# A gate projection moved from the merge to the front of the kernel, row by row beside the modulation's weight stream

**Profile.** The page is one execution under the profiler, slowest core; times in us unless marked ns, Lnnn a source line. Parts: engine busy times, 40 slices in busy tenths (PEclk is TensorE's granted clock), DMA queues, the critical chain, the costliest instruction groups (busy, mean ns, idle before and its releaser), DMA issues.

```text
span 3032.1 us, 61460 instructions
## 1 busy us (share of the span) xinstructions
PE 2889.7 (95%) x24528; PEld 2748.1 (91%) x24528; DVE 2012.0 (66%) x3150; ACT 1339.9 (44%) x1891; POOL 168.9 (6%) x290
## 2 busy tenths in 40 slices
PE   1799999999999999999999999999999999999997
PEld 0699999999988888889999999888889999999997
DVE  7967988767577777785446566664666666665455
ACT  1354445444355555554345444223454444444443
POOL 0111011211000000010000000011000000000000
PEclk7899999999999999999999999999999999999999
DMA  9977577888557666675454555310445555555552
GB/s 395 308 253 223 174 236 258 281 282 279 182 159 235 209 213 214 206 248 194 180 186 141 174 167 163 98 45 5 154 151 167 180 184 189 180 181 181 189 182 97
DMA packets 407685, 586.92 MB, mean 194 GB/s; under 512 B 20417, under 2 KB 368705, under 8 KB 390017
## 3 DMA queue, kind: packets, MB, share of 16 engines
q1 hardware_dynamic: 384864, 517.28, 51.2%
q0 software_dynamic: 20480, 67.13, 6.5%
q10 hardware_dynamic: 2208, 0.66, 0.1%
HBM read 582.91 MB, written 2.10 MB: 193 GB/s over the span
## 4 chain that ended last, share of the span: by engine, by line
PE 91%; DVE 6%; DMA 1%; ACT 1%; SPq 0%; issue 0%; DVEq 0%; ACTq 0%
PE bank L469 20%; PE bank L471 20%; PE bank L470 20%; PE bank L476 16%; PE bank L477 8%; PE bank L1216 4%; DVE ring L2119 1%; DVE wlo L403 1%; DMA ring<-w_ada_turned_dram 1%; PE bank L772 1%; DMA ring<-w_in_dram 1%; DVE mats L2774 0%; PE bank L1097 0%; DVE hraw L799 0%; DVE hx L805 0%
## 5 line engine op out<-in xcount | busy, mean ns | idle before, releaser
L403 DVE TENSOR_TENSOR wlo<-ring,whi 128x1024 fp32r<-128x1024 f32 x908 | 1088.2, 1220 | 500.0 <-ACT whi L392 495.8
L392 ACT ACTIVATE whi<-ring 128x1024 fp32r<-128x1024 f32 x908 | 941.3, 1052 | 863.2 <-PE bank L471 573.1
L469 PE MATMUL bank<-hx,whi 128*128 128x256 f32 (+3 forms) x2720 | 779.1, 286 | 16.2 <-DVE wlo L403 11.7
L471 PE MATMUL bank<-hx,wlo 128*128 128x256 f32 (+3 forms) x2720 | 771.6, 284 | 0.0
L470 PE MATMUL bank<-hx,whi 128*128 128x256 f32 (+3 forms) x2720 | 771.0, 283 | 0.0
L476 PE MATMUL bank<-hx,whi 128*128 128x512 f32 x2112 | 742.6, 395 | 2.6 <-DVE wlo L403 2.1
L477 PE MATMUL bank<-hx,wlo 128*128 128x256 f32 x2112 | 592.4, 280 | 0.0
L469 PE MATMUL bank<-xs,whi 128*128 128x256 f32 (+1 forms) x1920 | 541.2, 282 | 1.6 <-issue 1.0
L471 PE MATMUL bank<-xs,wlo 128*128 128x256 f32 (+1 forms) x1920 | 542.0, 282 | 0.0
L470 PE MATMUL bank<-xs,whi 128*128 128x256 f32 (+1 forms) x1920 | 541.6, 282 | 0.0
L469 PEld LDWEIGHTS bank<-hx,whi 128*128 128x128 f32 x2720 | 513.6, 189 | 28.8 <-issue 15.9
(11 more groups left out here) (331 smaller groups left out, 2562.8 us busy)
## 6 DMA issues: line engine op xcount, KB each, us to landing
ring<-w_in_dram SPq DMA_DIRECT2D x136, 1024.0 KB, 5.4
ring<-w_up_dram SPq DMA_DIRECT2D x88, 1024.0 KB, 5.1
ring<-w_down_dram SPq DMA_DIRECT2D x88, 1024.0 KB, 4.8
ring<-w_gate_up_dram SPq DMA_DIRECT2D x88, 1024.0 KB, 5.1
late_ring<-w_ada_turned_dram POOLq DMA_DIRECT2D x256, 256.0 KB, 4.4
ring<-w_oab_dram SPq DMA_DIRECT2D x32, 1024.0 KB, 5.4
ring<-w_ada_turned_dram SPq DMA_DIRECT2D x28, 1024.0 KB, 7.5
ring<-w_out_dram SPq DMA_DIRECT2D x16, 1024.0 KB, 5.2
```

Of the source, the lines that this page charges most:

```text
L392: nc.scalar.activation(half_of(whi, u, h, n), ring[:, u % PLAN[phase][3], h * n // 2:(h + 1) * n // 2], ACT.Copy)\
L403: nc.vector.tensor_tensor(half_of(wlo, u, h, n), ring[:, u % PLAN[phase][3], h * n // 2:(h + 1) * n // 2], half_of(whi, u, h, n).bitcast(F ...
L469: nc.tensor.matmul(out_ap, a[0], b[0], start=start, stop=False, **kw)
L471: return nc.tensor.matmul(out_ap, a[1], b[0], start=False, stop=stop, **kw)
```

**Old kernel.**

| | before |
|---|---|
| median of 3 runs | 3030.61 us (3028.34 to 3030.67) |
| the profiled execution | 3033.8 us, its span 3032.1 us |
| TensorE matmul busy | 2889.7 us (95%) |
| VectorE busy | 2012.0 us (66%) |
| ScalarE busy | 1339.9 us (44%) |
| GpSimd busy | 168.9 us (6%) |
| mean DMA rate | 194 GB/s |

**Reference program.**

```python
c_act = jax.nn.silu(c)
mod = c_act @ w_ada[layer] + b_ada[layer]          # 2048 -> 6 * 2048
sh1, sc1, gt1, sh2, sc2, gt2 = jnp.split(mod[:, None, :], N_MOD, axis=-1)
h = rmsnorm(x, g_mix[layer]) * (1 + sc1) + sh1
x = x + (1 + gt1) * mixer(h, positions, ...)

def mixer(h, pos, w_in, w_a, w_b, w_o):
    proj = h @ w_in
    q_a, k_a, v_a, q_b, k_b, v_b, qi, ki, wi, g_a, g_b = jnp.split(proj, offsets, axis=-1)
    y_a = stick_breaking_attention(q_a, k_a, v_a) @ w_a
    y_b = dsa_attention(rope(q_b, pos), rope(k_b, pos), v_b, rope(qi, pos), rope(ki, pos), wi) @ w_b
    merged = jax.nn.sigmoid(g_a) * y_a + jax.nn.sigmoid(g_b) * y_b
    return merged @ w_o
```

**Change tried.** Gate A is no longer made in the merge. It becomes a phase "ga" in front of "sb": 16 units, each one row block (128 input features by all 2048 gate columns) of w_in, summed over the 16 steps into all eight PSUM banks. Step k needs only tile k of h. The sync queue interleaves one gate row with two rows of the modulation, which now have a ring of four slots of their own in work. POOL multiplies the tiles of x by the norm's inverse, ScalarE adds biases, makes gain and h (rounded and not) tile by tile, and VectorE makes the two row sums, the weights' rest and h's rest of each step. ScalarE applies the sigmoid to the 128x4096 result in two halves; it is stored to a DRAM tensor of 2 MiB, and read back in two halves at the merge's start and after its first iteration. The merge keeps 4 units an iteration in 4 slots, and its late sums are spread anew; the first projection no longer waits for h by quarters but for the first sigmoid. The run of matmuls on constants ahead of the first projection is gone. Semaphores and the copies of silu(c) are rearranged.

```diff
@@ -85,9 +85,9 @@
-ADA_FIRST = 4
-STREAM = [("ada", 1, 28, 4, 1), ("sb", 4, 6, 3, 1), ("ki", 1, 2, 2, 3), ("qi", 1, 8, 4, 1), ("dsa", 4, 6, 3, 1),
-          ("merge", 8, 6, 3, 1), ("wo", 4, 4, 4, 1), ("up", 11, 8, 4, 1), ("down", 11, 4, 4, 1),
+ADA_SLOTS = 4
+STREAM = [("ga", 1, 16, 4, 1), ("sb", 4, 6, 3, 1), ("ki", 1, 2, 2, 3), ("qi", 1, 8, 4, 1), ("dsa", 4, 6, 3, 1),
+          ("merge", 8, 4, 4, 1), ("wo", 4, 4, 4, 1), ("up", 11, 8, 4, 1), ("down", 11, 4, 4, 1),
           ("rkv", 3, 8, 4, 1), ("lora", 1, 4, 4, 2), ("conv2", 4, 6, 3, 1),
           ("mix2", 2, 8, 4, 1), ("up2", 11, 8, 4, 1), ("down2", 11, 4, 4, 1)]
 PLAN = {p[0]: p for p in STREAM}
...
@@ -620,12 +626,29 @@
                 f = u % 2 * KD + u // 2
                 return feature_major(A["w_ada_turned"])[:, f:f + 1, :]
             sp.dma_start(c_all, A["c_rows"]).then_inc(c_landed, 16)
-            for u in range(ADA_FIRST):
-                sp.dma_start(ada_first[:, u:u + 1, :], ada_row(u)).then_inc(early_landed[u], 16)
-                if u == 1:
-                    sp.dma_start(res[:, :, META:NT], A["xT"]).then_inc(x_loaded, 16)
+
+            def load_ada(u):
+
+                if u >= ADA_SLOTS:
+                    sp.wait_ge(ada_used, u - ADA_SLOTS + 1)
+                sp.dma_start(ada_tile(u).unsqueeze(1), ada_row(u)).then_inc(ada_landed[u % ADA_SLOTS], 16)
+            load_ada(0)
+            load_ada(1)
+            sp.dma_start(res[:, :, META:NT], A["xT"]).then_inc(x_loaded, 16)
             sp.dma_start(params[:], A["params"]).then_inc(params_in, 16)
-            free = [None] * NSLOT
+            for k in range(KD):
+                if k >= NSLOT:
+                    sp.wait_ge(lo_done, twice("ga", k - NSLOT, 0) + 2)
+                sp.dma_start(weights(k % NSLOT, 1, D), feature_major(A["w_in"])[:, k:k + 1, GATE_OFF:GATE_OFF + D])\
+                    .then_inc(landed[k % NSLOT], 16)
+                for u in (2 * k + 2, 2 * k + 3):
+                    if u < 2 * KD:
+                        load_ada(u)
+                if k == 4:
+                    sp.dma_start(consts[:], A["consts"]).then_inc(consts_in, 16)
+            sp.wait_ge(ada_used, 2 * KD)
+            sp.dma_start(posi, A["pos"]).then_inc(consts_in, 16)
+            free = [(lo_done, twice("ga", KD - NSLOT + s, 0) + 2) for s in range(NSLOT)]
             def phase(name, units):
...
@@ -832,12 +849,19 @@
                 pe.wait_ge(h_lo, KD * (handed_on[0] - 1) + (quarter + 1) * (KD // 4))
-            pe.wait_ge(consts_in, 16)
-            pe.wait_ge(ada_used, 2 * KD - 5)
-            keep_warm(2, 18)
+            handed_on[0] += 1
+            for k in range(KD):
+                for h in range(2):
+                    is_split(pe, "ga", k, h, 0)
+                    if h == 0:
+                        tile_handed(k)
+                    for m in range(h * KW, (h + 1) * KW):
+                        last = threefold(bank[:, m // 2, (m % 2) * T:(m % 2 + 1) * T], [x[:, k % 2, m * P:(m + 1) * P] for x in (whi, wlo)],
+                                         [x[:, k, :] for x in h1], k == 0 and m % 2 == 0, False)
+                    last.then_inc(used, 1)
+            pe.wait_ge(consts_in, 32)
             phase_end(pe, 1, meet=False)
             phase_end(pe, 2, meet=False)
-            handed_on[0] += 1
             def halves(quarter, k=KH):
...
@@ -848,8 +872,8 @@
                 for quarter in range(4):
                     half = quarter // 2
-                    if first(i) and n == 0 and phase == "sb":
-                        hand_over(quarter)
+                    if first(i) and n == 0 and quarter == 0 and phase == "sb":
+                        pe.wait_ge(gated, 1)
                     is_split(pe, phase, 2 * n + half, quarter % 2, i)
                     w = parts(half, KH, UNIT)
                     for t in range(2):
...
@@ -1020,29 +1044,30 @@
             def merge(i):
                 if first(i):
                     dsa_scores(4)
-                for s, b in enumerate((GATE_A, GATE_B)):
+                else:
+                    pe.wait_ge(GATE_B_READ, i * 2)
+                for quarter in range(4):
+                    half = quarter // 2
+                    is_split(pe, "merge", half, quarter % 2, i)
+                    w = parts(half, KH, UNIT)
+                    for t in range(2):
+                        for k in halves(quarter):
+                            kk_ = half * KH + k
+                            last = threefold(bank[:, GATE_B, t * T:(t + 1) * T], [x[:, k, t * P:(t + 1) * P] for x in w],
+                                             [x[:, kk_, :] for x in h1], kk_ == 0 and t == 0, kk_ == KD - 1)
+                    last.then_inc(used, 1)
+                    if first(i) and quarter == 2:
+                        dsa_turns(4)
+                if first(i):
+                    dsa_values(4)
+                for s, b in enumerate((OUT_A, OUT_B)):
                     if not first(i):
-                        pe.wait_ge(merge_read[2 + s], i * 2)
-                    for quarter in range(4):
-                        half = quarter // 2
-                        is_split(pe, "merge", 2 * s + half, quarter % 2, i)
-                        w = parts(half, KH, UNIT)
-                        for t in range(2):
-                            for k in halves(quarter):
-                                kk_ = half * KH + k
-                                last = threefold(bank[:, b, t * T:(t + 1) * T], [x[:, k, t * P:(t + 1) * P] for x in w],
-                                                 [x[:, kk_, :] for x in h1], kk_ == 0 and t == 0, kk_ == KD - 1)
-                        last.then_inc(used, 1)
-                    if first(i):
-                        (dsa_turns, dsa_values)[s](4)
-                for s, b in enumerate((OUT_A, OUT_B)):
-                    if first(i):
-                        pe.wait_ge(y_lo, s + 1)
-                    else:
-                        pe.wait_ge(merge_read[s], i * 2)
+                        pe.wait_ge((OUT_A_READ, OUT_B_READ)[s], i * 2)
                     y = (yas, ybs)[s]
                     for h in range(2):
-                        is_split(pe, "merge", 4 + s, h, i)
+                        if first(i):
+                            pe.wait_ge(y_lo, 1 if s == 0 else 2 + h)
+                        is_split(pe, "merge", 2 + s, h, i)
                         w = parts(s, KW, UNIT)
                         for t in range(2):
                             for k in halves(h):
...
@@ -1592,8 +1617,36 @@
             for n in range(2):
                 nc.scalar.activation(c_chunk[n], c_all[:, n * LATE:(n + 1) * LATE], ACT.Copy).then_inc(c_ready, 1)
             act.wait_ge(params_in, 16)
-            hand_act(T, mod[:, 0, :], lambda: round_unit("sb", 0, 0))
-            round_unit("sb", 1, 0)
+
+            def modulation(k):
+
+                act.wait_ge(ada_used, 2 * k + 2)
+                nc.scalar.activation(mod[:, 0, k:k + 1], mod[:, 0, k:k + 1], ACT.Identity, bias=param("b_ada", k))
+                step(nc.scalar.activation(gain[:, 0, k:k + 1], mod[:, 1, k:k + 1], ACT.Identity, scale=param("g_mix", k),
+                                          bias=mod[:, 2, k:k + 1]))
+            for k in range(KD):
+                last = nc.scalar.activation(mod[:, 2, k:k + 1], param("b_ada", KD + k), ACT.Identity, scale=param("g_mix", k),
+                                            bias=param("g_mix", k))
+            step(last)
+            modulation(0)
+            for k in range(KD):
+                round_unit("ga", k, 0)
+                act.wait_ge(h_scaled, k + 1)
+                h_of = dict(scale=gain[:, 0, k:k + 1], bias=mod[:, 0, k:k + 1])
+                nc.scalar.activation(hhi[:, k, 0:T], hT[:, k, 0:T], ACT.Identity, **h_of)
+                nc.scalar.activation(hT[:, k, 0:T], hT[:, k, 0:T], ACT.Identity, **h_of).then_inc(h_hi, 1)
+                if k + 1 < KD:
+                    modulation(k + 1)
+            handed["act"] += 1
+            round_unit("sb", 0, 0)
+            for q in range(2):
+                act.wait_ge(used, twice("ga", KD - 1, 0) + q + 1)
+                nc.scalar.activation(gate_a[:, q * KW:(q + 1) * KW, :].rearrange("p a t -> p (a t)"),
+                                     bank[:, 4 * q:4 * q + 4, :].rearrange("p b t -> p (b t)"), ACT.Sigmoid).then_inc(gated, 1)
+                if q == 0:
+                    round_unit("sb", 1, 0)
+            act.wait_ge(gated, 2)
+            act.dma_start(gate_store, gate_a).then_inc(gates_spilled, 16)
             phase_end(act, 1, meet=False)
             phase_end(act, 2, meet=False)
...
@@ -1718,31 +1772,37 @@
             def merge(i, last):
                 if first(i):
                     act.wait_ge(y_lo, 1)
-                    act.dma_start(c_merge, A["c_rows"][:, 2 * LATE:D]).then_inc(c_landed, 16)
+                    for n in range(2, NCHUNK):
```

(206 more changed lines are left out.)

1 line of the change is left out of this document (removed).

**Effect.** Faster: a run takes 0.57% less time than it did.

| | before | after |
|---|---|---|
| median | 3030.67 us (3028.34 to 3032.36, 5 runs) | 3012.55 us (3010.79 to 3017.88, 5 runs) |
| ratio | 1 | 0.9943, 95% interval 0.9928 to 0.9957 |
| span of the profiled execution | 3032.1 us | 3009.1 us |
| TensorE matmul busy | 2889.7 us | 2887.4 us |
| GpSimd busy | 168.9 us | 196.7 us |

The kernel is faster by 18.1 us in the medians; the profiled execution after was its fastest run, so the two traces lie 23.0 us apart.

What follows compares the result with a forecast made beforehand. TensorE was taken to end the run. Merge matmuls moved out -91 us, longer front +55, half clock spared -3, new merge waits +6: -33 us, so 2997 us, range 2978 to 3016.

Steps and rivals of the forecast that it cites:

- The front, forecast 55 us longer: Before the first projection: 16 gate steps beside the modulation's stream end near 161 us, so that projection starts 55 us later.
- 41 us and 15 steps of 7.7 to 8 and a last unit of 5.7: In the front: first step ends about 41 us, then 15 at 7.7 to 8 us and a last unit, ending near 161.
- The norm, forecast for 32 us: In the front: the norm is ready near 32 us, as before, so the first step ends about 41 us.
- The half-clock stretch, forecast 3 us back: Ahead of the first projection: matmuls at 0.21 us each up to 111 us are mostly spared, saving 3 us.
- The strongest way to a slower kernel: In the front: gapped TensorE stays at half clock, projection starts near 202 us, run about 3039 us (+8); slower given 0.04.
- The merge, forecast 6 us of new waits: In the merge: DMA's need rises to 323 GB/s, nearly full, so 6 us of new waits are charged.

**Why the kernel got faster, and by less than the middle of the forecast.**

The main cause: 768 matmuls at 0.118 us, 91 us of TensorE's time, were taken out of the merge, where TensorE was busy without a gap, and set into a front where it had idled while 32 MiB of modulation weights streamed. There they cost nothing of their own: with only one product of three left in that front, its steps kept their length and the first projection began at 163.6 us instead of 162.7. What the move costs is the longer front, 56.6 us in the traces, since 16 MiB more must be loaded and their rests (the low parts of the split weights) made by VectorE, and 16 us of waits and half clock in the merge and just behind it. The gain was 18.1 us in the medians, ratio 0.9943 (0.9928 to 0.9957), and 23.0 us in the two traces. The forecast was 2997 us in a range from 2978 to 3016, and 3012.55 lies near its slow end.

- **The front, forecast 55 us longer, was 56.6.** The sum was near, and that was in part luck, as its parts were not. Its own terms, 41 us and 15 steps of 7.7 to 8 and a last unit of 5.7, give 162 to 167 us and not the 161 that was written. Each step was put at the time of 3 MiB at 410 GB/s. Measured, the first three steps took 9.2 to 9.7 us, the next ones 7.0 us on VectorE, the later ones about 7.5 us on DMA at 420 GB/s. The norm, forecast for 32 us, was ready at 39.2, behind a rest of the weights on VectorE, though the first step was done near 41 us as forecast. The end has a tail that the forecast did not name: the first projection's weights are asked for only after the last row sum, at 152.0 us, and the sigmoid that the projection waits for comes after their rounding and ends at 162.6 us. TensorE's last unit ran beside it and left a gap of 0.5 us. The slow first steps were not foreseen either: GpSimd made its 16 tiles in one go from 39.2 to 67.1 us, and while it ran VectorE's row sum took 2.81 us instead of 2.28 and its rest about 1.7 instead of 1.22. With the same products on VectorE both were at 2.29 and 1.23 us from the start and the front ended 2.4 us sooner. The Trainium skill, GPSIMD Engine Reference, section Specifications, says that GpSimd shares its SBUF interfaces with VectorE and that the two contend when VectorE's instruction has two SBUF inputs. The trace agrees: each of these has two, and each grew by 0.5 us. The growth did not go with the length: h's rest, an eighth of the row sum's size, grew by 0.5 us too, from 0.41 to 0.94. From 41.3 to 67.1 us GpSimd made 13 tiles, and 13 such instructions of VectorE were longer. That fits the two taking turns instruction by instruction, which is inferred and not shown.
- **The half-clock stretch, forecast 3 us back, gave 3.3** together with a 0.9 us wait for weights: the changed kernel was 56.6 us behind at the first projection and 53.3 at the attention's first transpose. Before, 24 matmuls had come at 0.21 us and then TensorE had waited at 120.9 us; both are gone.
- **The strongest way to a slower kernel, TensorE held at 1.2 GHz by its gaps, did not come.** The granted clock was 0.76 at 40 to 60 us, 0.91 at 60 to 80 and 1.00 after that, with gaps of 1.0 to 1.9 us in each step from 80 us on (from one matmul's start to the next). When the matmuls of a step were cut to a third, the clock was 0.76 at 80 to 100 us and 0.50 at 100 to 120.
- **The merge, forecast 6 us of new waits, had 16. This is the term that missed.** The reason given was that DMA's need would rise to 323 GB/s, nearly full. The need did rise (322 GB/s, share 0.95), and yet TensorE kept 0.120 us a matmul through most of the merge. The time went at its end. The last iteration has VectorE make twelve late sums (row sums over the rest of the modulation's weights) ahead of everything that the output projection needs, six of them before a weights' rest, and ScalarE may not write that projection's first operand before all are done, because it lies where the late rows lie. The rows come through four slots, and the chain of waits goes through two loads there, of 7.0 and 5.4 us. TensorE waited 4.1 and 6.1 us and came back at the half clock each time, 16 matmuls at 0.21 us, which costs 3 us more. Three shorter waits for weights' rests, 2.3 us in all, make up nearly all the rest of the 16. With the last iteration's late loads and sums left out both gaps vanished and the kernel took 2997.2 us, 15.4 less. With all sums kept but a quarter of the late bytes it took 3003.9: the first gap went, 4.7 of the second's 6.1 us stayed. So a full DMA is not needed for the stall, and bytes made it longer. The seventh iteration made as many sums spread out, at a DMA share of 0.91 to 0.95, without such a stall; that spreading the last twelve would cure it is argued from this, as no run moved them.

Open ends: the traces differ by 23.0 us and the medians by 18.1, and runs of the changed kernel spread over 7 us where those of the kernel before spread over 4. What makes that spread, and the 2.0 us that the traces differ by behind the output projection, was not found.

**What to carry to other kernels.**

Work of the busiest engine can be moved into a stretch where another resource streams. Here it was then free, but the bytes that it brought and the helpers' work on them were not: price the stretch by its slowest helper and by its bytes, each step by each, and follow what the next phase waits for at its end. When a pipelined stage loses a third of its work, look at what rode in its shadow, above all in the last iteration, where side work has no later place to go: twelve small sums behind a ring of four slots cost two waits and the half clock behind them there. And tiles given to GpSimd to relieve VectorE made VectorE's two-input instructions 0.5 us longer while it ran; left on VectorE they ended the front 2.4 us sooner. Spreading them over the steps on GpSimd was not tried.

**What the runs showed of the hardware.**

- GpSimd's 128x256 product of two SBUF tensors took 0.7 us in each of the first three, which ran while VectorE was idle, and 2.0 us on average in the other 13, beside a busy VectorE (25.8 us from 41.3 to 67.1 us). VectorE's product of the same shape took 0.43 us.
- The DMA engines moved 419 to 422 GB/s in rows of 8 KB a partition. Beside that the Trainium skill, DMA: Bandwidth & Descriptors, section Bandwidth, has 425 GB/s for one load of 16 MB issued from GpSimd; the stream of 1 MiB loads from the sync queue came close to it.
- TensorE kept the full clock from 80 to 120 us with a gap of 1.2 to 1.7 us from one matmul's start to the next in every step; with two thirds of its matmuls left out there it was granted 0.50 to 0.76. Behind waits of 4.1 and 6.1 us at the merge's end 16 matmuls each came at the half clock.
